# Three matmul passes per block in other orders: repeated activations, two groups in turns between two banks, or pass by pass

## The diff under test

The three passes are issued one by one. In tiles 2 and 4 (the last), two neighbouring `u` groups, or two neighbouring `d` groups of the first two parts, are issued together: each pass of each block goes to the first group's bank and then to the second's. Both groups' weights and banks are waited for at the start, and both signal at the end. In tile 1 the two passes with high activations come first, then the low activations. In tile 3 a group does its first pass over all blocks, then the second, then the third. Tile 0, and the groups of tiles 2 and 4 that aren't paired, keep the old order. No other engine's program is changed.

```diff
--- before.py
+++ after.py
@@ -615,15 +615,46 @@
                 pe.matmul(out, w_hi[:, sl, c], lo, start=False, stop=False)
                 return pe.matmul(out, w_lo[:, sl, c], hi, start=False, stop=last)
 
-            def group(e):
+            def one_pass(n, k, p, x, out, first, last):
+
+                c, (hi, lo) = slice(k * P, k * P + P), x
+                w = (w_lo if p == 1 else w_hi)[:, n % WS, c]
+                return pe.matmul(out, w, lo if p == 2 else hi, start=first, stop=last)
+
+            def arrived(e):
                 n = NUM[e]
-                done = HB if e[0] == "out" and e[1] == 0 and e[2] < HALVES else 0
                 pe.wait_ge(w_lo_done if n else first_lo, n + 1)
                 ready(e)
                 if n >= MB:
                     taken(pe, ORDER[n - MB])
+
+            def two_groups(e, f):
+
+                arrived(e)
+                arrived(f)
+                xs, w = operands(e)
+                last = (len(xs) - 1, 2)
+                for k, x in enumerate(xs):
+                    if e[0] == "u" and e[2] == 0 and ("ln1", e[1]) in RUNNING and k % 2 == 0:
+                        pe.wait_ge(h_ready, ready_before(e[1]) + k // 2 + 1)
+                    for p in range(3):
+                        for n in (NUM[e], NUM[f]):
+                            mm = one_pass(n, k, p, x, ps[:, n % MB, 0:w], (k, p) == (0, 0), (k, p) == last)
+                            if (k, p) == last:
+                                mm.then_inc(pe_main, 1)
+
+            def group(e):
+                n = NUM[e]
+                done = HB if e[0] == "out" and e[1] == 0 and e[2] < HALVES else 0
+                arrived(e)
                 xs, w = operands(e)
                 out = ps[:, n % MB, 0:w]
+                if e[1] == 3:
+                    for p in range(3):
+                        for k, x in enumerate(xs):
+                            mm = one_pass(n, k, p, x, out, (k, p) == (0, 0), (k, p) == (len(xs) - 1, 2))
+                    mm.then_inc(pe_main, 1)
+                    return
                 for k in range(done, len(xs)):
                     if n == 0 and k == HB:
                         pe.wait_ge(w_lo_done, 1)
@@ -632,8 +663,15 @@
                         pe.wait_ge(mix_lo, k - HB + 1)
                     if e[0] == "u" and e[2] == 0 and ("ln1", e[1]) in RUNNING and k % 2 == 0:
                         pe.wait_ge(h_ready, ready_before(e[1]) + k // 2 + 1)
-                    mm = multiply(n, k, xs[k], out, k == 0, k == len(xs) - 1)
+                    if e[1] == 1:
+                        for p in range(3):
+                            mm = one_pass(n, k, p, xs[k], out, (k, p) == (0, 0), (k, p) == (len(xs) - 1, 2))
+                    else:
+                        mm = multiply(n, k, xs[k], out, k == 0, k == len(xs) - 1)
                 mm.then_inc(pe_main, 1)
+
+            def paired(e):
+                return e[1] in (2, LAST) and (e[0] == "u" or e[0] == "d" and e[2] < 2)
 
             def values_by_token(t):
                 pe.wait_ge(v_done, t + 1)
@@ -739,7 +777,10 @@
                 mm.then_inc(var_done, 1)
 
             for e in PLAN:
-                if e[0] in MAIN:
+                if e[0] in MAIN and paired(e):
+                    if e[-1] % 2 == 0:
+                        two_groups(e, (*e[:-1], e[-1] + 1))
+                elif e[0] in MAIN:
                     group(e)
                 elif e[0] == "out_half":
                     out_half(e[1])
```

## The computation

```python
proj = x @ w_in                       # 1024 -> 1792: q, k, v and the two halves of a GLU
attn = window_attention(q, k, v)      # chunks of 64, window 128, sinks
c = silu(layer_norm(causal_dwconv(glu)))            # 31 taps
mix = concat([attn, c]) @ w_out       # 1024 -> 1024
h = layer_norm(ALPHA * x + mix)
up = h @ w_up                         # 1024 -> 5632
upc = causal_dwconv(up)               # 3 taps
f = (silu(upc[:, :D_FF]) * upc[:, D_FF:]) @ w_down  # 2816 -> 1024
ple = sigmoid(h @ w_pg + b_pg) * (p @ w_pe)
y = layer_norm(ALPHA * h + f + ple)
```

## The kernel as it stood

| what | value |
| --- | --- |
| median of 3 runs | 2371.38 us |
| profiled execution, its span | 2373.1 us |
| PE (matmuls) busy | 2340.8 us (99%), 12687 instructions |
| PEld (weight loads) busy | 2177.9 us (92%), 12687 instructions |
| ScalarE, VectorE, GpSimd busy | 1134.7, 1423.1, 1363.5 us |
| chain that ended last | PE 97%, DVE 2%, ACT 1% |
| GpSimd low part of weights, 128x512 | 1060 pieces, mean 1298 ns, two for a full panel |
| granted TensorE clock | nine tenths or more in 39 of 40 slices, 8 tenths in the last |

### Its profile

One profiled execution on the slowest core, in us unless ns is written; L12 is line 12 of the kernel. 1 busy time (PEld: TensorE's weight loads), 2 busy tenths in 40 slices (PEclk: granted clock), 3 DMA queues, 4 the chain that ended last, 5 costly groups with the idle time before them and its releaser, 6 DMA issues.

```text
span 2373.1 us, 32868 instructions
## 1 busy us (share of the span) xinstructions
PE 2340.8 (99%) x12687; PEld 2177.9 (92%) x12687; DVE 1423.1 (60%) x2072; ACT 1134.7 (48%) x1859; POOL 1363.5 (57%) x1084
## 2 busy tenths in 40 slices
PE   8999999999999999999999999999999999999997
PEld 8989999999989899999988999999989999899996
DVE  6968777635766665437766665267666553663233
ACT  4546654433554543434554434256535343574453
POOL 7555566576554554657545554676555547576653
PEclk9999999999999999999999999999999999999998
DMA  5433434354333333353433333444323325344433
GB/s 195 128 120 107 124 116 125 102 162 151 116 120 102 100 107 107 114 158 115 131 106 94 107 115 92 142 150 149 104 92 107 115 90 153 116 158 139 142 114 96
DMA packets 99979, 289.77 MB, mean 122 GB/s; under 512 B 13425, under 2 KB 37105, under 8 KB 99825
## 3 DMA queue, kind: packets, MB, share of 16 engines
q1 hardware_dynamic: 82032, 261.70, 35.6%
q10 hardware_dynamic: 17792, 25.97, 3.3%
HBM read 278.74 MB, written 8.99 MB: 121 GB/s over the span
## 4 chain that ended last, share of the span: by engine, by line
PE 97%; DVE 2%; ACT 1%; POOL 0%; DMA 0%; issue 0%; DVEq 0%; ACTq 0%
PE ps L614 31%; PE ps L615 31%; PE ps L616 31%; PE ps L702 1%; PE ps L673 1%; PE ps L693 1%; PE ps L682 1%; DMA a_raw<-in_xT 0%; POOL w_lo L546 0%; DVE h_lo L1438 0%; DVE sq L1397 0%; ACT w_hi L776 0%; POOL a_lo L560 0%; ACT a_hi L801 0%; PE ps L649 0%
## 5 line engine op out<-in xcount | busy, mean ns | idle before, releaser
L546 POOL TENSOR_TENSOR w_lo<-w_raw,w_hi 128x512 fp32r<-128x512 f32 (+2 forms) x1060 | 1349.2, 1298 | 973.3 <-ACT w_hi L776 967.2
L776 ACT CAST w_hi<-w_raw 128x1024 fp32r<-128x1024 f32 (+2 forms) x529 | 516.4, 981 | 553.4 <-PE ps L616 479.9
L614 PE MATMUL ps<-h_hi,w_hi 128*128 128x450 f32 (+5 forms) x2080 | 742.3, 357 | 0.2 <-DVE h_lo L1438 0.2
L615 PE MATMUL ps<-h_lo,w_hi 128*128 128x450 f32 (+5 forms) x2080 | 735.6, 354 | 0.0
L616 PE MATMUL ps<-h_hi,w_lo 128*128 128x450 f32 (+5 forms) x2080 | 734.7, 353 | 0.0
L614 PEld LDWEIGHTS ps<-h_hi,w_hi 128*128 128x128 f32 x2080 | 392.2, 189 | 30.8 <-issue 7.7
L615 PEld LDWEIGHTS ps<-h_lo,w_hi 128*128 128x128 f32 x2080 | 392.3, 189 | 22.1 <-issue 1.5
L616 PEld LDWEIGHTS ps<-h_hi,w_lo 128*128 128x128 f32 x2080 | 391.9, 188 | 21.1
L614 PE MATMUL ps<-f_hi,w_hi 128*128 128x448 f32 (+2 forms) x1072 | 382.3, 357 | 0.6 <-issue 0.6
L615 PE MATMUL ps<-f_lo,w_hi 128*128 128x448 f32 (+2 forms) x1072 | 377.8, 352 | 0.0
L616 PE MATMUL ps<-f_hi,w_lo 128*128 128x448 f32 (+2 forms) x1072 | 377.8, 352 | 0.0
(11 more groups left out here) (160 smaller groups left out, 1925.1 us busy)
## 6 DMA issues: line engine op xcount, KB each, us to landing
w_raw<-in_panels SPq DMA_DIRECT2D x450, 512.0 KB, 3.5
w_raw<-in_panels SPq DMA_DIRECT2D x40, 384.0 KB, 3.0
xres<-in_xT ACTq DMA_DIRECT2D x24, 224.0 KB, 2.9
out_yT<-res ACTq DMA_DIRECT2D x3, 1792.0 KB, 6.2
w_raw<-in_panels SPq DMA_DIRECT2D x40, 128.0 KB, 2.1
a_raw<-in_xT ACTq DMA_DIRECT2D x4, 896.0 KB, 5.9
x_raw<-in_xT SPq DMA_DIRECT2D x2, 896.0 KB, 5.8
a_raw<-in_xT ACTq DMA_DIRECT2D x2, 768.0 KB, 6.3
```

The source lines that it names most:

```text
L546: ins = pool.tensor_tensor(w_lo[:, n % WS, c], w_raw[:, n % RS, c], w_hi[:, n % WS, c].bitcast(F32), ALU.subtract)
L614: pe.matmul(out, w_hi[:, sl, c], hi, start=first, stop=False)
L615: pe.matmul(out, w_hi[:, sl, c], lo, start=False, stop=False)
L776: act.copy(w_hi[:, n % WS, 0:w], w_raw[:, n % RS, 0:w]).then_inc(w_hi_done, 1)
```

## Expected

The prediction took TensorE to bound the kernel, busy 2340.8 us of 2373.1 us. It summed 2371 + 11 (waits before down parts) + 6 (late weights) + 0 (spacing) = 2388 us, range 2374 to 2402.

## Measured

Slower: a run takes 0.67% more time than it did.

The changed kernel took 2389.01 us (median of 4 runs, 2387.82 to 2389.87) against 2371.19 us before (4 runs, 2370.43 to 2373.69): a ratio of 1.0067, 95% interval 1.0055 to 1.0080. It is slower by about 16 us by the ratio, 17.8 us by the medians.

What follows compares the result with a forecast made beforehand.

Steps and rivals of the forecast that it cites:

- The path: At the first two down parts of tiles 2 and 4, TensorE waits for f_lo: 4 x 2.7 = 11 us.
- The weights: In pairs, chiefly of the narrower tile 4, ScalarE and GpSimd deliver weights late: 6 us added.
- The spacing: In tiles 1 to 4 the new matmul orders keep the spacing of 0.16 to 0.17 us: 0 us.
- The rival: Alternating banks or pass order hides a fixed gap, 8 ns on each paired matmul: 23 us, giving 2365 us; faster 0.09.

## Review

### Why the prediction came out right

**The main cause.** The change makes the kernel slower by 0.67% because the two up groups in front of each down part now end together, and the down part must wait for work that used to run behind the second of them. In tiles 2 and 4, four times, TensorE waits until ScalarE has evicted the first group, cast a weight panel and cast `f_hi` of the pair before, and VectorE has written its `f_lo`: 9.9 us of idle in the profile, where there were 0.6 us before. With only these eight up groups issued singly again, the kernel took 1.0012 of the time before, so 0.55% of the 0.67%, about 13 us (give or take 4), went with them.

**The path, by its rows.** The prediction took the chain from the eviction to the end of `f_lo` as 2.7 us and put all of it on TensorE's path four times, 11 us. The chain measured 2.7 us again (1237.17 to 1239.91). What it costs differs by what TensorE has left to do: at 1240.02 eight attention matmuls of 1.1 us cover a part and 1.67 us of idle is left, while at the other three starts nothing stands between and 2.7 to 2.8 us is idle. So 9.9 us in place of 11. Of these, 1.6 us at the first down part of tile 4 were still there with the groups issued singly, so 8.3 us of idle went, where about 13 us of time came back. The clock (below) accounts for a part of that difference: the mean granted clock was 0.996 in all four timed runs of the changed kernel and 0.9974 on average in the ten runs with the single groups. By an estimate from these two numbers that is at most some 3 us of 2389, to within about 1 us, because each run's clock is recorded to a thousandth; the rest stays open. The prediction had no such term.

**The weights.** The prediction added 6 us for pairs whose weights come late, most of it in tile 4 with its shorter pairs. With the pairs in front of the down parts issued singly, the remaining pairs cost 0.23% against the kernel with no pairs at all (1.0012 against 0.9989), about 5.5 us. Within the noise all of it lies in tile 4: with the up groups of tile 4 single as well, and the other pairs kept, the kernel took 0.9986 of the time before, no more than with no pairs. The trace of the changed kernel shows 3.4 us of it as waits for GpSimd's low part, at three pairs of tile 4, the longest at its first pair (the timelines of TensorE, GpSimd and ScalarE):

```profile
2055.63 0.56 PE L622 MATMUL ps<-h_hi,w_hi 128*128 128x356 f32 x2 [1.69 <-POOL w_lo L546]
```

```profile
2049.31 8.99 POOL L546 TENSOR_TENSOR w_lo<-w_raw,w_hi 128x512 fp32r<-128x512 f32 x5 [6.96 <-ACT w_hi L817]
```

```profile
2046.21 1.26 ACT L1047 ACTIVATE h_raw<-h_raw,par 128x354 f32<-128x354 f32 x2
2047.50 0.79 ACT L1051 CAST h_hi<-h_raw 128x708 fp32r<-128x708 f32 x1
2048.19 1.99 ACT L817 CAST w_hi<-w_raw 128x1024 fp32r<-128x1024 f32 x2
```

GpSimd sat idle for 6.96 us until ScalarE, busy with a layer norm (`h_raw`, `h_hi`), got to its casts, and then worked without a pause. Before, the first of the two groups could start with its own panel; a pair needs both. In all, the trace with only the pairs in front of the down parts taken apart has 3.9 us more of waits for GpSimd's low part than the trace with no pairs (4.4 against 0.5) and 1.1 us more at the first down part of tile 4 (1.6 against 0.5): 5.0 us of the 5.5. In tile 2, where a pair is longer, no such wait appears: 7 us of work does fit into 9.6 us.

**The spacing.** The prediction gave the new orders of passes 0 us, because before the change a matmul with the same weights, one with other weights and one in another bank all followed after the same 0.16 to 0.17 us. That holds to within 1.5 ns for each matmul. Mean distances between the starts of successive 450-column matmuls, worked out from the traces over 1035 matmuls a tile (distances of 300 ns and more left out):

| tile | order after | before | after |
| --- | --- | --- | --- |
| 1 | high activations twice, then low | 206.1 ns | 205.4 ns |
| 2 | two groups in turns | 206.1 ns | 204.6 ns |
| 3 | pass by pass | 206.1 ns | 205.2 ns |

With pairs but no turns, tile 2 measured 205.4 ns. So there is a small gain, 0.7 to 1.5 us for these matmuls of a tile, and it is of the size that the runs show: with the new orders in tiles 1 and 3 alone the kernel took 0.9989 of the time before (0.9980 to 0.9998). The prediction missed it, and it hides in the sum.

**The rival.** The other side was that the spacing holds a fixed gap of which turns between banks would hide 8 ns a matmul, 23 us in all. The new orders hide about 1.5 ns at most, and the turns by themselves 0.8 ns of it (205.4 against 204.6). With the turns taken out and the joint waits kept the kernel took 1.0069 of the time before, as slow as with them; with 1728 matmuls in turns, but neither a pair in front of a down part nor an up pair in tile 4, it took 0.9986. A change of bank at every matmul costs nothing that the trace shows: the matmuls of 356 columns in tile 4 follow each other every 164.1 ns with turns and every 164.4 ns in pairs without. That fits what the Trainium skill (PSUM — Partial Sum Buffer, "The four PSUM rules") says, that each bank is a separate physical SRAM.

Nor do the distances point to a fixed gap of that size. Before the change they were 163.6 ns at 356 columns and 206.1 ns at 450, which is 0.45 ns for each column more. By an estimate from these two widths some 3 ns would be left at no columns at all. The Trainium skill (TensorE: Matmul & The Clock Gate, "Back-to-back issue gap") gives N/2.4 + 2.5 ns for an isolated warm gap, 190 ns for 450 columns by an estimate from that page, and 131 ns at 512 columns for a stream with a weight load for each matmul. The trace here, such a stream, shows 206 ns at 450 columns, and the measurement decides; no order of passes tried here brought it below 204.6 ns.

**The sum.** In the ratios the parts are +0.55% for the pairs in front of the down parts, +0.23% for the other pairs and -0.11% for the orders of tiles 1 and 3. They make up 0.67% by construction, and each has an interval of 0.1 to 0.2% to either side. The prediction's +11, +6 and 0 us stand against about +13, +5.5 and -2.6 us. Both waits were the right mechanism and nearly the right size. That the point, 2388 us, lies about 1 us from the measured time is luck: the first pairs cost somewhat more, partly by the clock, and the spacing gave some of it back.

### What to carry to other kernels

Joining two units of work so that they end together also moves everything that waits for the first of them to the end of the second. Look for the consumer that stands right behind such a pair and needs the tail of the chain started by its first half; leaving those four pairs unjoined took back most of the loss here. The order of passes inside the joined work was worth at most 1.5 ns of 206 ns a matmul, so here it could be chosen for the waits alone.

### What the runs showed of the hardware that was not expected

Much the same wait of TensorE was followed by a stretch at half the clock in one place and not in another: waits of 1.9 to 3.0 us were, and waits of 1.7 to 2.8 us weren't. After the four waits for the down parts, the changed kernel's stretches show (us, busy time of the engines, granted clock, share of DMA and GB/s):

```profile
1240.00:1244.00 4.00, 3.98 (x19) 3.66 (x20) 3.35 (x6) 1.89 (x3) 3.94 (x4) 1.00 0.37 111
1366.70:1370.70 4.00, 4.00 (x20) 3.72 (x21) 3.35 (x6) 1.32 (x2) 3.89 (x4) 1.00 0.37 109
2131.60:2135.60 4.00, 3.96 (x25) 3.99 (x26) 1.71 (x3) 1.66 (x3) 4.00 (x4) 1.00 1.02 374
2229.80:2233.80 4.00, 3.98 (x17) 4.00 (x18) 1.71 (x3) 1.63 (x3) 4.00 (x4) 0.64 0.30 86
```

The third and the fourth follow the same idle of 2.79 us, and only in the fourth did the granted clock fall, from 2.4 to 1.2 GHz for part of the stretch. In the kernel with the pairs but without turns, with waits of 1.87 to 2.96 us, it fell after all four:

```profile
1241.20:1245.20 4.00, 3.96 (x12) 3.56 (x13) 3.35 (x6) 1.91 (x3) 3.92 (x4) 0.57 0.38 93
1369.70:1373.70 4.00, 3.96 (x14) 3.57 (x15) 3.35 (x6) 1.41 (x2) 3.93 (x4) 0.66 0.37 98
2135.30:2139.30 4.00, 4.00 (x15) 4.00 (x16) 1.71 (x3) 1.60 (x3) 4.00 (x4) 0.57 1.03 379
2235.40:2239.40 4.00, 3.95 (x13) 3.98 (x14) 1.71 (x3) 1.67 (x3) 4.00 (x4) 0.50 0.34 82
```

What it costs is read from the first six pairs of matmuls after the wait in the changed kernel's timeline, at full clock and at half:

```profile
2131.64 0.56 PE L622 MATMUL ps<-f_hi,w_hi 128*128 128x354 f32 x2 [2.79 <-issue]
...
2133.32 0.48 PE L622 MATMUL ps<-f_lo,w_hi 128*128 128x354 f32 x2
...
2229.82 0.93 PE L622 MATMUL ps<-f_hi,w_hi 128*128 128x354 f32 x2 [2.79 <-issue]
...
2232.83 0.48 PE L622 MATMUL ps<-f_lo,w_hi 128*128 128x354 f32 x2
```

The sixth pair starts 1.68 us after the first in one case and 3.01 us in the other, so 1.3 us were lost. Four such falls would be 5 us, by an estimate from these rows. The kernel before shows one too, after a wait of 2.43 us for a mean, and so does the changed kernel at the same place (0.79 over the 8 us from 2031 in both). The kernel with tiles 1 and 3 alone has the same wait and kept its clock:

```profile
2032.00:2036.00 4.00, 3.92 (x11) 3.15 (x12) 2.33 (x3) 0.62 (x2) 0.89 (x1) 0.57 0.63 214
```

```profile
2030.00:2034.00 4.00, 4.00 (x19) 3.49 (x20) 2.98 (x3) 0.53 (x1) 0.72 (x1) 1.00 0.52 197
```

So part of the difference between two single profiled executions is which of their waits the clock answered: of the 12.9 us here (2386.0 against 2373.1) about 1.3 us are the one fall that the changed kernel has more. That the ratio says 16 isn't explained by it.
